# Triangular inverses on both halves of the partitions: even columns below, odd columns above

## The chip, the cores and the metric

The kernel runs on one core of a Trainium2 chip. The metric is the device time of one execution in microseconds (us). Before the change three runs took 2269.09, 2272.14 and 2276.57 us; their median is 2272.14 us. The engines are named TensorE (PE in the profile), VectorE (DVE), ScalarE (ACT), GpSimd (POOL) and SyncE (SP); SyncE issues most transfers here.

## The reference

Two layers of a backbone with three token mixers run over 256 context and 256 latent tokens (512 in all, width 1024). The change lies in the second mixer, the gated DeltaNet, which works by chunks of 64 tokens in two directions over eight heads:

```python
    l_strict = jnp.where(strict, jnp.einsum('bnthd,bnshd->bnhts', k_beta, k) * decay, 0.0)
    eye = jnp.eye(C, dtype=jnp.float32)
    t_inv = lax.linalg.triangular_solve(eye + l_strict, jnp.broadcast_to(eye, l_strict.shape),
                                        left_side=True, lower=True, unit_diagonal=True)
    u = jnp.einsum('bnhts,bnshv->bnthv', t_inv, v_beta)
    w = jnp.einsum('bnhts,bnshd->bnthd', t_inv, k_beta * jnp.exp(g_cum)[..., None])
```

For every chunk, head and direction the inverse of a unit lower triangular matrix is needed before the scan over the chunks can start.

## The kernel before

The tokens lie in four tiles of 128. `schedule()` writes one list of items for the whole program, `settle` shifts some of them by fixed numbers, and every engine walks through that one list and issues its own part of each item in its order. An engine does its items strictly in that order, so an item that waits holds up what stands behind it on the same engine. Semaphores (`done(item, engine)`) tie the engines together.

The DeltaNet of a layer runs as four groups `g` of two heads; with two layers there are eight rounds, numbered 0 to 7 below (`rounds(l, g)`). One round goes like this.

- **Head** (`d1`, `d2`, `dd`, `dt` for each tile): TensorE, VectorE and ScalarE build the decayed triangular matrices. Their 32x32 diagonal blocks, 64 per round (4 tiles x 2 heads x 2 directions x 4 blocks), are staged in SBUF; SyncE writes them to the DRAM scratch `LD` (lines 982 to 990).
- **Solve** (`sol`, lines 1025 to 1062, GpSimd alone): the 64 blocks are read back with one whole block in each of 64 partitions (`SLA`, 1024 numbers each, line 1035), beside them the betas (`SLB`, line 1036). GpSimd multiplies the matrices by beta (line 1040), clears the result `SLY` (line 1041), puts beta on its diagonal (line 1042), and runs 31 steps of forward substitution. Step `j` takes column `j` of the matrix times row `j` of the result, for all rows below (line 1046), and subtracts it (line 1048); it works on `(31-j)*(j+1)` numbers in each partition. Every instruction waits for the one ahead of it (`link`). The result goes to the DRAM scratch `XD` (line 1055) and returns to SBUF as `LAND`, with the rows of the blocks on 128 partitions (line 1061, 2048 runs of 32 numbers).
- **Invert** (`dv`, `dw`, `dx`, `dya`, `dyb`, `dx6`, `dy6`): VectorE waits for the landing and turns the blocks by four STREAM_TRANSPOSEs (`dv`, line 2104, `LANDT<-LAND`); ScalarE distributes them (`dw`, lines 1699 and 1704); TensorE multiplies small matrices (`dx` first) which join the 32x32 blocks into the 64x64 inverses.
- **Scan** (`sk`, `sq`, `st`, `su`, `sa`): the scan over the tiles. It needs the inverses.

The weights stream through four slots of a ring; the dense projections of the other mixers are woven into this list, and TensorE fills the waits of a round with them as far as the list lets it. In the list the head of round `g+1` stands among the invert items of round `g`, so that a solve normally has one scan and its fill to hide behind. In the last group of each layer (rounds 3 and 7) the head of the round stands just ahead of the preceding round's invert. In round 0 and round 4 the solve runs beside the projections and gates at the start of the DeltaNet part.

`SLY` is 128 partitions x 1024 in the work area of this phase; only 64 partitions of `SLA` and `SLY` are used by the solve.

Of the kernel before, what the change touches and what calls it, by code (L numbers as in the profile page):

```python
# [8 lines left out]
ALU = mybir.AluOpType  # L9
# [446 lines left out]
def hybrid_block(nc, x, c, ctx_in, c_ctx, norm_w, ada_w, ada_b, w_in, gla_gate_w2, gla_gate_b, gla_norm_w,  # L456
# [53 lines left out]
    with ExitStack() as stack:  # L510
# [70 lines left out]
        bVN = area(1, 512)  # L581
        bR = bVN
        STGT = bVN[:, 256:512].rearrange("p (s n) -> p s n", s=TT)
        LAND = area(1, TT * P).rearrange("p (s n) -> p s n", s=TT)
        LANDT = O[:, :, D - P:D]
        XN = O[:, :, D - 2 * P:D - P]
# [111 lines left out]
        s_lout = stack.enter_context(nc.semaphore("l_out"))  # L698
        s_lblk = stack.enter_context(nc.semaphore("l_blocks_in"))
        s_xout = stack.enter_context(nc.semaphore("x_blocks_out"))  # L700
        s_land = stack.enter_context(nc.semaphore("x_blocks_in"))
        s_zero = stack.enter_context(nc.semaphore("zeros_set"))

# [254 lines left out]
        def _(sp):  # L958
# [6 lines left out]
            for at, (_, scratch, _, u) in enumerate(sorted(todo, key=lambda t: t[:3])):  # L965
# [9 lines left out]
                elif u[0] == "dg":  # L975
                    l = u[1]
                    sp.wait_ge(*done(u, "act", "bt"))
                    for g in range(4):
                        for r in range(2):
                            sp.dma_start(BD[l, g, :, 2 * r:2 * r + 2].rearrange("t u n -> u t n"),  # L980
                                         BT[r * BH + 2 * g:r * BH + 2 * g + 2, :, :]).then_inc(s_beta, 16)
                else:
                    _, l, g, tt = u
                    sp.wait_ge(*done(u, "dve"))
                    if rounds(l, g):
                        sp.wait_ge(s_lblk, 32 * rounds(l, g))
                    for r, src in ((0, STGT[:, tt, :]), (1, STG[:, tt, 2 * BASE:4 * BASE])):
                        at = (4 * tt + 2 * r) * NBLK * BLOCK_D
                        sp.dma_start(LD[0, at:at + 2 * NBLK * BLOCK_D].rearrange("(u p j) -> p u j", u=2, j=BASE),
                                     src.rearrange("p (u j) -> p u j", u=2)).then_inc(s_lout, 16)  # L990

        @block.gpsimd
        def _(pool):
# [4 lines left out]
            for it in plan:  # L998
# [26 lines left out]
                elif k == "sol":  # L1025
                    _, l, g = it
                    n, q = rounds(l, g), 2 * BASE
                    rows = slice(0, q)
                    a = SLA[rows, :].rearrange("q (i j) -> q i j", i=BASE)
                    y = SLY[rows, :].rearrange("q (i j) -> q i j", i=BASE)  # L1030
                    pool.wait_ge(s_lout, 16 * 2 * TT * (n + 1))
                    pool.wait_ge(s_beta, 128 * (l + 1))
                    if n:
                        pool.wait_ge(*done(("sol", (n - 1) // 4, (n - 1) % 4), "pool"))
                    pool.dma_start(SLA[rows, :], systems(LD)).then_inc(s_lblk, 16)
                    pool.dma_start(SLB[rows, :], BD[l, g].rearrange("t u (b i) -> (t u b) i", i=BASE)).then_inc(s_lblk, 16)
                    pool.wait_ge(s_lblk, 32 * (n + 1))
                    if n:
                        pool.wait_ge(s_xout, 16 * n)
                    pool.tensor_tensor(a, a, bc(SLB[rows, :], 2, [q, BASE, BASE]), ALU.mult)  # L1040
                    link(pool, "pool", pool.memset(SLY[rows, :], 0.0))
                    link(pool, "pool", pool.tensor_copy(SLY[rows, 0:BASE * BASE:BASE + 1], SLB[rows, :]))
                    for j in range(BASE - 1):
                        m, w = BASE - 1 - j, j + 1
                        t = SLT[rows, 0:m * w].rearrange("q (i c) -> q i c", i=m)
                        link(pool, "pool", pool.tensor_tensor(t, a[:, j + 1:BASE, j:j + 1].broadcast_to([q, m, w]),  # L1046
                                                              y[:, j:j + 1, 0:w].broadcast_to([q, m, w]), ALU.mult))
                        ins = pool.tensor_tensor(y[:, j + 1:BASE, 0:w], y[:, j + 1:BASE, 0:w], t, ALU.subtract)  # L1048
                        if j < BASE - 2:
                            link(pool, "pool", ins)  # L1050
                    ins.then_inc(signal(it, "pool"), 1)
                    pool.wait_ge(*done(it, "pool"))
                    if n:
                        pool.wait_ge(s_land, 16 * n)
                    pool.dma_start(systems(XD), SLY[rows, :]).then_inc(s_xout, 16)
                    pool.wait_ge(s_xout, 16 * (n + 1))
                    if g:
                        pool.wait_ge(*done(("dv", l, g - 1), "dve"))
                        pool.wait_ge(*done(("dw", l, g - 1), "act"))
                        pool.wait_ge(*done(("dyb", l, g - 1), "pe"))  # L1060
                    pool.dma_start(LAND[:, :, :].rearrange("p s (u c) -> p (s u) c", c=BASE),
                                   XD[0, :].rearrange("(v p c) -> p v c", p=P, c=BASE)).then_inc(s_land, 16)
                elif k == "norm" and it[1]:
                    l = it[1]
                    pool.wait_ge(*done(("out", l - 1, 7), "dve"))
# [715 lines left out]
        def _(dve):  # L1781
            entered = set()
            V_ = nc.vector
            for it in plan:
# [308 lines left out]
                elif k == "dv":  # L2093
# [4 lines left out]
                    else:  # L2098
                        for tt in tiles(l):
                            dve.wait_ge(*done(("yT", l, 0, tt, 1), "pe"))  # L2100
                        V_.memset(XN, 0.0)
                    dve.wait_ge(s_land, 16 * (rounds(l, g) + 1))
                    for tt in range(TT):
                        ins = V_.transpose(LANDT[:, tt, :], LAND[:, tt, :])  # L2104
                elif k == "dx":
# [182 lines left out]
```

## Time and profile before

| | before |
|---|---|
| runs (median of 3) | 2272.14 us |
| profiled execution: its own time | 2264.7 us |
| profiled execution: span | 2262.9 us |
| TensorE busy | 2144.7 us (95%) |
| VectorE busy | 929.3 us (41%) |
| ScalarE busy | 845.4 us (37%) |
| GpSimd busy | 363.9 us (16%) |
| mean granted clock of TensorE, as a share of full speed | 0.979 |

The profile shows one execution. The time around its span is 1.8 us. A line number such as L1046 is a line of the kernel before; `WORK` stands for all tiles of the work area (`SLA`, `SLY`, `LAND` and others), and `bank` for a PSUM bank. In the timeline the number in brackets is the time that the engine stood idle ahead of the instruction, and behind the arrow stands what ended it. Busy time of a line is a sum over the whole run; what a wait costs is read at its place.

### The profile page before, as it was taken

Reading aid. Unit: us, or ns where it says so; the run is one execution under the profiler, and the core shown is the slowest. Engines: PE = TensorE matmul, PEld = TensorE weight load, DVE = VectorE, ACT = ScalarE, POOL = GpSimd, SP = SyncE. Lnnn points to the kernel's source line nnn. Section 1 sums busy time; section 2 is a strip of 40 time slices with the busy share of each in tenths; the row PEclk is TensorE's granted clock in tenths of the full one; section 3 lists DMA queues with packets and bytes.
Section 4 is the critical chain, followed back from the end, with each engine's and each line's share of the span. In section 5 each row is a group of like instructions: output and inputs, shape, how many; then the busy total and the mean of one; then the engine's idle time right before and its main releaser. Section 6 shows DMA issues by size and latency. Waiting matters only on the chain. (4 is left out here: it accounts for less than half of the span.)

```text
span 2262.9 us, 31475 instructions
## 1 busy us (share of the span) xinstructions
PE 2144.7 (95%) x10970; PEld 1464.3 (65%) x10970; DVE 929.3 (41%) x2271; ACT 845.4 (37%) x2205; POOL 363.9 (16%) x591
## 2 busy tenths in 40 slices
PE   6999899999989999999999999999989978999998
PEld 3667576655555786555674446777576657877687
DVE  2023374757563325433331120236566653343321
ACT  2123263536443224444331112246455443244420
POOL 1000007071542000000000010000734752000000
PEclk8999999999999999999999999999999999999999
DMA  8224412211212022111222333121322222332333
GB/s 287 70 75 142 141 41 63 87 50 53 84 29 66 29 65 87 58 42 44 75 75 74 112 116 113 59 76 40 119 76 69 65 71 69 100 104 74 120 123 120
DMA packets 191420, 190.16 MB, mean 84 GB/s; under 512 B 28559, under 2 KB 185955, under 8 KB 190755
## 3 DMA queue, kind: packets, MB, share of 16 engines
q1 hardware_dynamic: 186048, 171.08, 23.9%
q0 software_dynamic: 3648, 16.72, 2.3%
q8 instruction: 93, 1.52, 0.3%
q10 hardware_dynamic: 1571, 0.34, 0.1%
q14 instruction: 60, 0.49, 0.1%
HBM read 178.62 MB, written 9.50 MB: 83 GB/s over the span
## 5 line engine op out<-in xcount | busy, mean ns | idle before, releaser
L1084 PE MATMUL bank<-hT,ring 128*128 128x512 f32 (+2 forms) x1856 | 718.8, 535 | 3.0 <-DVE hT L1845 1.5
L1084 PEld LDWEIGHTS bank<-hT,ring 128*128 128x128 f32 (+1 forms) x1856 | 332.6, 190 | 257.5 <-issue 240.0
L1084 PE MATMUL bank<-ring,hT 128*128 128x256 f32 (+2 forms) x2112 | 454.2, 370 | 11.6 <-DMA ring<-in_w_in_dram 11.6
L1084 PE MATMUL bank<-WORK 128*128 128x128 f32 (+6 forms) x3056 | 392.9, 287 | 42.0 <-DVE O L2104 17.7
L1084 PEld LDWEIGHTS bank<-ring,hT 128*128 128x128 f32 x2112 | 383.4, 192 | 75.2 <-issue 28.4
L1084 PEld LDWEIGHTS bank<-WORK 128*128 128x128 f32 (+4 forms) x3056 | 322.0, 171 | 145.9 <-issue 123.8
L1084 PE MATMUL bank<-yT,ring 128*128 128x512 f32 (+1 forms) x768 | 272.0, 492 | 0.0
L1084 PEld LDWEIGHTS bank<-yT,ring 128*128 128x128 f32 x768 | 140.4, 192 | 84.5 <-issue 76.0
L1048 POOL TENSOR_TENSOR WORK<-WORK 64x31 f32<-64x31 f32 (+15 forms) x248 | 152.0, 613 | 19.4
L2031 DVE SCALAR_TENSOR_TENSOR WORK<-WORK,CW 128x512 f32<-128x512 f32 (+1 forms) x192 | 147.1, 766 | 2.3
L1046 POOL TENSOR_TENSOR WORK<-WORK 64x31 f32<-64x31 f32 (+15 forms) x248 | 142.3, 574 | 19.5
L1437 ACT ACTIVATE E<-bank 128x512 f32<-128x512 f32 (+1 forms) x84 | 44.9, 535 | 253.5 <-PE bank L1084 253.3
L1072 POOL DMA_DIRECT2D yT<-xs x2 | 1.1, 536 | 808.0 <-DVE MT L1915 808.0
L1084 PE MATMUL bank<-ring,WORK 128*128 128x384 f32 (+1 forms) x272 | 108.4, 536 | 0.0
L1449 ACT ACTIVATE WORK<-bank 128x128 f32<-128x128 f32 (+3 forms) x182 | 47.2, 271 | 133.0 <-PE bank L1084 133.0
L1084 PE MATMUL bank<-MT,ring 128*128 128x512 f32 (+1 forms) x256 | 83.8, 486 | 2.7 <-DVE MT L1915 2.7
L1087 PEld LDWEIGHTS bank<-K,WORK 128*128 128x128 f32 (+1 forms) x506 | 64.9, 145 | 31.5 <-issue 23.8
L1087 PE MATMUL bank<-K,WORK 128*128 128x128 f32 (+1 forms) x506 | 82.9, 282 | 0.0
L1084 PEld LDWEIGHTS bank<-ring,WORK 128*128 128x128 f32 x272 | 50.3, 190 | 37.9 <-issue 22.0
L1084 PEld LDWEIGHTS bank<-MT,ring 128*128 128x128 f32 x256 | 48.5, 190 | 37.2 <-issue 30.1
L1933 DVE SCALAR_TENSOR_TENSOR WORK<-bank,WORK 128x512 f32<-128x512 f32 x16 | 11.1, 692 | 139.2 <-ACT WORK L1439 139.2
L1641 ACT ACTIVATE WORK<-bank 128x512 f32<-128x512 f32 (+1 forms) x48 | 26.8, 559 | 98.1 <-PE bank L1084 98.1
(205 smaller groups left out, 2085.1 us busy)
## 6 DMA issues: line engine op xcount, KB each, us to landing
ring<-in_w_in_dram SPq DMA_DIRECT2D x92, 1024.0 KB, 5.2
ring<-in_ada_w_dram SPq DMA_DIRECT2D x24, 1024.0 KB, 6.0
ring<-in_w_branch_dram SPq DMA_DIRECT2D x24, 1024.0 KB, 5.1
ring<-in_w_out_dram SPq DMA_DIRECT2D x8, 1024.0 KB, 5.0
ring<-in_mla_q_up_dram SPq DMA_DIRECT2D x8, 576.0 KB, 4.6
xs<-yT POOLq DMA_DIRECT2D x2, 2048.0 KB, 10.6
ring<-in_mla_kv_up_dram SPq DMA_DIRECT2D x8, 512.0 KB, 3.7
yT<-xs POOLq DMA_DIRECT2D x2, 2048.0 KB, 9.1
```

What stands on the lines that cost most here:

```text
L1046: link(pool, "pool", pool.tensor_tensor(t, a[:, j + 1:BASE, j:j + 1].broadcast_to([q, m, w]), y[:, j:j + 1, 0:w].broadcast_to([q, m, w]), ...
L1048: ins = pool.tensor_tensor(y[:, j + 1:BASE, 0:w], y[:, j + 1:BASE, 0:w], t, ALU.subtract)
L1072: pool.dma_start(yT[:, :, :], xs[l]).then_inc(s_back, 16)
L1084: return nc.tensor.matmul(o, a, b, start=start, stop=stop, skip_group_check=True)
L1087: return nc.tensor.transpose(o, a, ident)
L1437: link(act, "act", nc.scalar.activation(dst, src, ACT.Abs))
L1449: ins = nc.scalar.activation(MT2[:, c0:c0 + w], ps[:, c0:c0 + w], ACT.Square, accum_out=mS[:, at + i:at + i + 1])
L1641: ins = nc.scalar.activation(PAD[:, 2 * pj + a0:2 * pj + 2, 2:258], ps[:, a0 * LC:T].rearrange("p (s n) -> p s n", n=LC), ACT.Copy)
L1933: ins = V_.scalar_tensor_tensor(LA[:, tt, :], ps[:, :], 0.0, LT1, ALU.min, ALU.subtract)
L2031: ins = V_.scalar_tensor_tensor(acc, src, wv, acc, ALU.mult, ALU.add)
```

## The change

The 64 systems now stand on all 128 partitions: partitions 0 to 63 compute columns 0, 2, 4, ... of each inverse, partitions 64 to 127 columns 1, 3, 5, ... of the same one. Both halves hold the whole matrix and the beta, so `LD` and `BD` are each read twice per round. Row `j` of the result then has `j//2+1` numbers per partition that can be other than zero in place of `j+1`, and a step works on `(31-j)*(j//2+1)` numbers. The clearing of the result, now 128x512, moves ahead of the wait for `LD`. The diagonal is set by two copies, one per half. The result goes out in one transfer of 128 rows of 512 numbers, and returns in two, one per half, each of 2048 runs of 16 numbers, to a landing area `LANDR` in the other half of `SLY`; one VectorE copy ahead of the four transposes puts the even and odd columns side by side into `LAND`. The wait of the return for the preceding round's `dv`, `dw` and `dyb` becomes a wait for its `dv` alone.

```diff
+        LANDR = SLY[:, 512:1024]
...
-                        sp.wait_ge(s_lblk, 32 * rounds(l, g))
+                        sp.wait_ge(s_lblk, 64 * rounds(l, g))
...
-                    rows = slice(0, q)
-                    a = SLA[rows, :].rearrange("q (i j) -> q i j", i=BASE)
-                    y = SLY[rows, :].rearrange("q (i j) -> q i j", i=BASE)
+                    a = SLA.rearrange("q (i j) -> q i j", i=BASE)
+                    y = SLY[:, 0:BASE * BASE // 2].rearrange("q (i k) -> q i k", i=BASE)
+                    if n:
+                        pool.wait_ge(s_xout, 16 * n)
+                    pool.wait_ge(s_beta, 128 * (l + 1))
+                    pool.memset(SLY[:, 0:BASE * BASE // 2], 0.0).then_inc(s_clear, 1)
                     pool.wait_ge(s_lout, 16 * 2 * TT * (n + 1))
-                    pool.wait_ge(s_beta, 128 * (l + 1))
...
-                    pool.dma_start(SLA[rows, :], systems(LD)).then_inc(s_lblk, 16)
-                    pool.dma_start(SLB[rows, :], BD[l, g].rearrange("t u (b i) -> (t u b) i", i=BASE)).then_inc(s_lblk, 16)
-                    pool.wait_ge(s_lblk, 32 * (n + 1))
-                    if n:
-                        pool.wait_ge(s_xout, 16 * n)
-                    pool.tensor_tensor(a, a, bc(SLB[rows, :], 2, [q, BASE, BASE]), ALU.mult)
-                    link(pool, "pool", pool.memset(SLY[rows, :], 0.0))
-                    link(pool, "pool", pool.tensor_copy(SLY[rows, 0:BASE * BASE:BASE + 1], SLB[rows, :]))
+                    for odd in range(2):
+                        rows = slice(odd * q, (odd + 1) * q)
+                        pool.dma_start(SLA[rows, :], systems(LD)).then_inc(s_lblk, 16)
+                        pool.dma_start(SLB[rows, :], BD[l, g].rearrange("t u (b i) -> (t u b) i", i=BASE)).then_inc(s_lblk, 16)
+                    pool.wait_ge(s_lblk, 64 * (n + 1))
+                    pool.wait_ge(s_clear, n + 1)
+                    link(pool, "pool", pool.tensor_tensor(a, a, bc(SLB, 2, [P, BASE, BASE]), ALU.mult))
+                    for odd in range(2):
+                        rows, first = slice(odd * q, (odd + 1) * q), odd * BASE // 2
+                        link(pool, "pool", pool.tensor_copy(SLY[rows, first:BASE * BASE // 2:BASE + 1], SLB[rows, odd:BASE:2]))
                     for j in range(BASE - 1):
-                        m, w = BASE - 1 - j, j + 1
+                        m, w = BASE - 1 - j, j // 2 + 1
...
-                    pool.dma_start(systems(XD), SLY[rows, :]).then_inc(s_xout, 16)
+                    pool.dma_start(XD[0, :].rearrange("(q x) -> q x", q=P), SLY[:, 0:BASE * BASE // 2]).then_inc(s_xout, 16)
                     pool.wait_ge(s_xout, 16 * (n + 1))
-                    if g:
-                        pool.wait_ge(*done(("dv", l, g - 1), "dve"))
-                        pool.wait_ge(*done(("dw", l, g - 1), "act"))
-                        pool.wait_ge(*done(("dyb", l, g - 1), "pe"))
-                    pool.dma_start(LAND[:, :, :].rearrange("p s (u c) -> p (s u) c", c=BASE),
-                                   XD[0, :].rearrange("(v p c) -> p v c", p=P, c=BASE)).then_inc(s_land, 16)
+                    if n:
+                        pool.wait_ge(*done(("dv", (n - 1) // 4, (n - 1) % 4), "dve"))
+                    for odd in range(2):
+                        at = odd * SYSTEMS * BLOCK_D // 2
+                        pool.dma_start(LANDR.rearrange("p (v h c) -> p v h c", h=2, c=BASE // 2)[:, :, odd, :],
+                                       XD[0, at:at + SYSTEMS * BLOCK_D // 2].rearrange("(v p c) -> p v c", p=P, c=BASE // 2)
+                                       ).then_inc(s_land, 16)
...
-                    dve.wait_ge(s_land, 16 * (rounds(l, g) + 1))
+                    dve.wait_ge(s_land, 32 * (rounds(l, g) + 1))
+                    link(dve, "dve", V_.tensor_copy(LAND[:, :, :].rearrange("p s (u k h) -> p (s u) k h", k=BASE // 2, h=2),
+                                                    LANDR.rearrange("p (v h k) -> p v k h", h=2, k=BASE // 2)))
```

How the instructions stand on GpSimd, from the start of a solve, before the change (in these rows the last numbers are the shape, partitions first):

```order
L1035 DMA WORK<-LD 64x1024
L1036 DMA WORK<-BD 64x32
L1040 ISA
L1040 TENSOR_TENSOR WORK<-WORK 64x1024
L1041 MEMSET WORK 64x1024
L1042 COPY WORK<-WORK 64x32
L1046 TENSOR_TENSOR WORK<-WORK 64x31
L1048 TENSOR_TENSOR WORK<-WORK 64x31
L1046 TENSOR_TENSOR WORK<-WORK 64x60
```

The same place after the change, up to the fourth step, and with line numbers of the changed kernel (line 1052 is the product, line 1054 the subtraction):

```order
L1035 MEMSET WORK 128x512
L1041 DMA WORK<-LD 64x1024
L1042 DMA WORK<-BD 64x32
L1041 DMA WORK<-LD 64x1024
L1042 DMA WORK<-BD 64x32
L1045 ISA
L1045 TENSOR_TENSOR WORK<-WORK 128x1024
L1048 COPY WORK<-WORK 64x16 x2
L1052 TENSOR_TENSOR WORK<-WORK 128x31
L1054 TENSOR_TENSOR WORK<-WORK 128x31
L1052 TENSOR_TENSOR WORK<-WORK 128x30
```

The clearing stands ahead of the reads, two reads and one copy are added, and each step has about half the numbers on twice the partitions; the count of step instructions stays at 62.

On VectorE the place is the `dv` item of round 0, first before the change:

```order
L2101 MEMSET O 128x4x128
L2104 STREAM_TRANSPOSE O<-WORK 128x128 x4
L2055 SCALAR_TENSOR_TENSOR WORK<-WORK,RS 128x512
L2090 TENSOR_TENSOR WORK<-bank,WORK 128x256 x2
L2061 SCALAR_TENSOR_TENSOR SQ<-bank,WORK,K 128x128 x8
```

and then after it (line 2113 is the transpose, line 2062 what was line 2055):

```order
L2108 MEMSET O 128x4x128
L2110 COPY WORK<-WORK 128x512
L2113 STREAM_TRANSPOSE O<-WORK 128x128 x4
L2062 SCALAR_TENSOR_TENSOR WORK<-WORK,RS 128x512
L2097 TENSOR_TENSOR WORK<-bank,WORK 128x256 x2
L2068 SCALAR_TENSOR_TENSOR SQ<-bank,WORK,K 128x128 x8
```

One copy stands ahead of the four transposes, in all eight rounds; the order of TensorE, ScalarE and SyncE does not change.

## Rows read from the trace of the kernel before

**Rows 1.** Page, part 1: busy us, share of the span and instructions, TensorE.

```profile
PE 2144.7 (95%) x10970; PEld 1464.3 (65%) x10970; DVE 929.3 (41%) x2271; ACT 845.4 (37%) x2205; POOL 363.9 (16%) x591
```

**Rows 2.** Waits of TensorE: line, releaser, us in total, times, longest us.

```profile
PE bank L1084 <- DVE O L2104: 17.7, 4, 6.2
```

**Rows 3.** Timeline, TensorE: start us, busy us, engine, line, operation, [idle before, releaser].

```profile
433.23 1.13 PE L1084 MATMUL bank<-WORK 128*128 128x128 f32 x8 [0.30 <-DVE WORK L2055]
644.52 0.18 PE L1084 MATMUL bank<-WORK 32*32 32x32 f32 x1 [3.60 <-DVE O L2104]
703.33 0.18 PE L1084 MATMUL bank<-WORK 32*32 32x32 f32 x1 [4.18 <-DVE O L2104]
1651.73 1.38 PE L1084 MATMUL bank<-WORK 128*128 128x128 f32 x5 [5.74 <-DVE WORK L2055]
1832.54 0.18 PE L1084 MATMUL bank<-WORK 32*32 32x32 f32 x1 [3.70 <-DVE O L2104]
1889.26 0.23 PE L1084 MATMUL bank<-WORK 32*32 32x32 f32 x1 [6.22 <-DVE O L2104]
```

**Rows 4.** Timeline, VectorE, turning the landed blocks (line 2104), and what follows.

```profile
528.94 0.69 DVE L2055 SCALAR_TENSOR_TENSOR WORK<-WORK,RS 128x512 f32<-128x512 f32 x1 [0.84 <-ACT RS L1444]
643.53 0.85 DVE L2104 STREAM_TRANSPOSE O<-WORK 128x128 f32<-128x128 f32 x4
702.29 0.89 DVE L2104 STREAM_TRANSPOSE O<-WORK 128x128 f32<-128x128 f32 x4 [8.72 <-DMA WORK<-XD]
1650.12 0.89 DVE L2104 STREAM_TRANSPOSE O<-WORK 128x128 f32<-128x128 f32 x4 [5.71 <-DMA WORK<-XD]
1733.34 0.89 DVE L2104 STREAM_TRANSPOSE O<-WORK 128x128 f32<-128x128 f32 x4 [0.25 <-DMA WORK<-XD]
1888.22 0.89 DVE L2104 STREAM_TRANSPOSE O<-WORK 128x128 f32<-128x128 f32 x4 [9.08 <-DMA WORK<-XD]
```

**Rows 5.** Timeline, GpSimd, the last of the eight solves.

```profile
1833.69 0.53 POOL L1035 DMA_DIRECT2D WORK<-LD  x1 [19.77 <-DMA LD<-WORK]
1837.55 1.90 POOL L1040 TENSOR_TENSOR WORK<-WORK 64x1024 f32<-64x1024 f32 x1 [2.80 <-DMA WORK<-BD]
1839.41 0.94 POOL L1041 MEMSET WORK<- 64x1024 f32 x1
1840.41 0.23 POOL L1042 COPY WORK<-WORK 64x32 f32<-64x32 f32 x1
1840.72 0.24 POOL L1046 TENSOR_TENSOR WORK<-WORK 64x31 f32<-64x31 f32 x1
...
1880.67 0.57 POOL L1055 DMA_DIRECT2D XD<-WORK  x1 [0.29 <-POOL WORK L1048]
1883.85 1.20 POOL L1061 DMA_DIRECT2D WORK<-XD  x1 [2.61 <-DMA XD<-WORK]
```

**Rows 6.** Groups by form, GpSimd: busy us, mean ns of one, idle before.

```profile
L1048 POOL TENSOR_TENSOR WORK<-WORK 64x256 f32<-64x256 f32 x8 | 6.4, 798 | 0.6
L1046 POOL TENSOR_TENSOR WORK<-WORK 64x256 f32<-64x256 f32 x8 | 6.0, 748 | 0.6
L1048 POOL TENSOR_TENSOR WORK<-WORK 64x31 f32<-64x31 f32 x16 | 5.3, 329 | 1.3
L1046 POOL TENSOR_TENSOR WORK<-WORK 64x31 f32<-64x31 f32 x16 | 5.0, 314 | 1.3
L1014 POOL MEMSET WORK<- 128x1024 f32 x2 | 1.9, 954 | 0.1
```

**Rows 7.** Page, part 5: the two lines of the 31 steps.

```profile
L1048 POOL TENSOR_TENSOR WORK<-WORK 64x31 f32<-64x31 f32 (+15 forms) x248 | 152.0, 613 | 19.4
L1046 POOL TENSOR_TENSOR WORK<-WORK 64x31 f32<-64x31 f32 (+15 forms) x248 | 142.3, 574 | 19.5
```

**Rows 8.** One line's instructions: the return of the blocks, us from issue to landing.

```profile
DMA to landing us min/median/max: 4.2/4.5/7.0
```

**Rows 9.** Groups by form, VectorE: a copy of 128x512.

```profile
L2112 DVE COPY WORK<-bank 128x512 f32<-128x512 f32 x8 | 5.5, 684 | 5.0 <-PE bank L1084 5.0
```

More of the change, by code:

```diff
@@ L700, in hybrid_block @@
         s_xout = stack.enter_context(nc.semaphore("x_blocks_out"))
+        s_clear = stack.enter_context(nc.semaphore("y_cleared"))
         s_land = stack.enter_context(nc.semaphore("x_blocks_in"))
@@ L1045, in _ @@
-                        t = SLT[rows, 0:m * w].rearrange("q (i c) -> q i c", i=m)
-                        link(pool, "pool", pool.tensor_tensor(t, a[:, j + 1:BASE, j:j + 1].broadcast_to([q, m, w]),
-                                                              y[:, j:j + 1, 0:w].broadcast_to([q, m, w]), ALU.mult))
+                        m, w = BASE - 1 - j, j // 2 + 1
+                        t = SLT[:, 0:m * w].rearrange("q (i c) -> q i c", i=m)
+                        link(pool, "pool", pool.tensor_tensor(t, a[:, j + 1:BASE, j:j + 1].broadcast_to([P, m, w]),
+                                                              y[:, j:j + 1, 0:w].broadcast_to([P, m, w]), ALU.mult))
@@ L1053, in _ @@
                     if n:
-                        pool.wait_ge(s_land, 16 * n)
-                    pool.dma_start(systems(XD), SLY[rows, :]).then_inc(s_xout, 16)
+                        pool.wait_ge(s_land, 32 * n)
+                    pool.dma_start(XD[0, :].rearrange("(q x) -> q x", q=P), SLY[:, 0:BASE * BASE // 2]).then_inc(s_xout, 16)
                     pool.wait_ge(s_xout, 16 * (n + 1))
-                    if g:
-                        pool.wait_ge(*done(("dv", l, g - 1), "dve"))
-                        pool.wait_ge(*done(("dw", l, g - 1), "act"))
-                        pool.wait_ge(*done(("dyb", l, g - 1), "pe"))
-                    pool.dma_start(LAND[:, :, :].rearrange("p s (u c) -> p (s u) c", c=BASE),
-                                   XD[0, :].rearrange("(v p c) -> p v c", p=P, c=BASE)).then_inc(s_land, 16)
+                    if n:
[5 more added lines that the diff above has]
+                                       ).then_inc(s_land, 16)
                 elif k == "norm" and it[1]:
```

## The prediction

> **What bounds the kernel now.** I read the page's busy times first. TensorE is busy for 2144.7 us, 95% of the span of 2262.9 us [rows 1]; GpSimd, whose work the change shortens, is busy for 16%. So a shorter solve is worth nothing by itself. It is worth only what TensorE stands idle because a solve came late, and all idle time of TensorE together is 118 us. The waits of TensorE name that share: 17.7 us, in four places, ended on the four transposes of line 2104 [rows 2], the first thing that VectorE does with a landed solve.
>
> Then I went through the eight rounds in the timelines of TensorE, VectorE and GpSimd, to see which of them really wait for the solve. VectorE idles ahead of its transposes until the transfer has landed in four rounds: 8.72 us in round 3, 5.71 in round 4, 0.25 in round 5 and 9.08 in round 7 [rows 4]. TensorE stands idle behind three of these: 4.18 us in round 3, 5.74 in round 4 (there it waits for line 2055, the next item behind the blocked transposes on VectorE) and 6.22 in round 7 [rows 3]. In rounds 2 and 6 TensorE also waits for the transposes, 3.60 and 3.70 us [rows 3], but in round 2 they start with no wait for a landing [rows 4]: VectorE is late with its own work (round 6 is alike). A shorter solve gives nothing there, and anything added on VectorE costs. So 4.18 + 5.74 + 6.22 = 16.1 us is all that the change can win.
>
> **The solve, step by step.** The priced example is round 7 [rows 5].
>
> *The 31 steps.* Before, the 31 products handle the sum of (31-j)(j+1) = 5456 numbers per partition, and so do the subtractions. Now it is the sum of (31-j)(j//2+1) = 2856, 2600 fewer on each line. From 31 to 256 numbers a product goes from 314 to 748 ns, a subtraction from 329 to 798 ns [rows 6] (the ends of 16 sizes per line), so a number costs 1.93 and 2.08 ns, and 2600 x 4.01 ns = 10.4 us. The sizes between lie somewhat above that line; reading every new size off all 16 gives 9.5 us, which I take. The 62 dispatches and the waits between them stay. This assumes that 128 partitions cost what 64 do. No row shows a two-input instruction on 128 partitions; the nearest are two clearings of 1024 numbers, 0.94 us on 64 partitions [rows 5] and 954 ns on 128 [rows 6]. They are equal, hence my value. The other end is a doubled price, which is a rival below.
>
> The Trainium skill (GPSIMD Engine Reference, section 3.1) gives about 2.6 cycles per number for a two-input instruction, at 1.2 GHz an estimate of 2.17 ns; by it the steps would save 11.3 us, not 9.5, and the trace's 1.93 and 2.08 ns decide.
>
> *Around the steps.* The clearing leaves the path: -0.94 us [rows 5]; its new place is GpSimd's idle time ahead of the read, 19.77 us in round 7 [rows 5]. The second copy and its wait add 0.31 us (0.23, and 0.08 until the next starts). Two more reads, each issued in 0.53 us, put the last one back by 1.06 us. The multiplication by beta stays at 1.90 us. The outward transfer moves the same bytes: 0.
>
> *The return.* Two issues in place of one: +1.20 us [rows 5]. The runs become half as long and twice as many. From issue to transposes the old return takes 1888.22 - 1883.85 = 4.37 us [rows 4, 5], less its issue 3.17; the outward transfer of the same bytes in 4 KB rows takes 1883.85 - 1880.67 = 3.18, less its issue 2.61. So 2048 short runs cost some 0.56 us, and twice as many another 0.56. The lower bound is 0 (the halves overlap), the upper is a second half as slow as the slowest return, 7.0 us [rows 8], which would add 2.6.
>
> Sum up to the landing: -9.5 - 0.94 + 0.31 + 1.06 + 1.20 + 0.56 = **7.3 us earlier**.
>
> *The copy on VectorE.* A 128x512 copy out of PSUM takes 684 ns [rows 9]; I take 0.7 us with its wait, between 0.5 and 0.9. It comes eight times, and behind it on VectorE wait the transposes, `dw` on ScalarE, `dx` on TensorE and the next `d1` and `dn` items.
>
> The weaker wait of the return is worth 0, because the outward transfer always ended last there: 2.61 us of idle time in round 7 [rows 5]. The longer read count that SyncE waits for before it writes `LD` refers to the preceding round, long landed: 0.
>
> **What reaches TensorE.** Round 3: transposes end 7.3 - 0.7 = 6.6 us earlier; TensorE lacks 4.18, so all 4.18 goes. Round 7: 6.6 against 6.22, so all of it goes, with 0.4 us to spare and 0.7 more because round 6 makes TensorE that much later. Round 4: VectorE reaches its item at 1650.12 - 5.71 = 1644.41, the landing comes near 1642.8, so the wait goes but the copy stays: 5.71 - 0.7 = 5.0. Together 15.4 us.
>
> Against that, the copy is paid where VectorE is what TensorE waits for: round 2, round 6, and round 0, where TensorE already waits 0.30 us for line 2055 behind the transposes [rows 3]. That is 3 x 0.65 = 1.95 us. In round 1 line 2055 idles 0.84 us for ScalarE [rows 4], which covers the copy: 0; in round 5 the same line stands behind ScalarE, and the 0.25 us of waiting [rows 4] go too: 0. What is late next at the three places is TensorE's own queue; no wait of it over 0.3 us follows within 100 us in round 3, so the gain stands.
>
> Net 15.4 - 1.95 = 13.4 us. The profiled execution took 2264.7 us, so it would be 2251.3; it was itself 7.4 us below the median of the runs (2272.14). The same difference from the median gives **2258.7 us**, 0.6% faster.
>
> **Rivals.**
>
> *Slower: the second 64 partitions cost a second pass.* If a two-input instruction on 128 partitions takes twice as long per number, the steps keep their (152.0 + 142.3) / 8 = 36.8 us per solve [rows 7] and only the additions remain: -0.94 + 0.31 + 1.06 + 1.20 + 0.56 = 2.2 us later, with the copy 2.9. Rounds 3, 4 and 7 lose 8.7, round 5 2.4, the three paid copies 1.95: 13 us, 2285 us. It decides from the point at which three gains no longer pay three copies, 3 (x - 0.7) = 1.95, so x = 1.35 us at the landing: the steps must shrink by 1.35 + 2.2 = 3.6 us, or the kernel gets slower. The equal clearings speak against it; that no two-input row has 128 partitions leaves it open.
>
> The Trainium skill (GPSIMD Engine Reference, section 2.1) says that each of eight cores serves 16 partitions of the same instruction; by that rule the pass is one and 2258.7 stands, by this rival it is 2285, and no run here shows it yet.
>
> *Half: the steps shrink by 5 us only*, because the price lies in the instruction and its order of rows rather than in the numbers. The landing comes 2.8 us earlier, 2.1 with the copy: 3 x 2.1 - 1.95 = 4.3 us, 2267.8. For it: the short first step of 31 numbers already takes 0.24 us of which little is per number [rows 5]. Against it: the slopes above.
>
> *Short runs: the return eats it.* With the second half at 7.0 us the landing gains 5.3 in place of 7.3; round 3 still has slack, round 4 loses about 0.4 and round 7 about 0.9: 12.1 us net, 2260. To undo the gain the return would have to grow by some 6 us.
>
> The Trainium skill (DMA: Bandwidth & Descriptors, Specifications) wants at least 512 B per piece for line rate; runs of 128 and of 64 B are both below it, and by the trace the 128 B ones cost 0.56 us in sum.
>
> *Same: TensorE gives the time back.* The waits go, but it then waits for weights or ScalarE a little later; 2270. For it: the dense work is what fills the waits, and its transfers follow TensorE's progress. Against it: after round 3 none of its waits within 100 us is longer than 0.3 us.
>
> **How the numbers follow.** A change under 0.3% cannot be told from none here. Forecast 0.65, the short runs 0.05 (also faster), half 0.12 (a third of it faster by over 0.3%), given back 0.10, second pass 0.08. Faster: 0.65 + 0.05 + 0.04 = 0.74, less 0.02 for noise, 0.72; same 0.20; slower 0.08. The range: below, all 16.1 us and the 3 us by which the lowest run lies under the median, some 2253, and 2251 if the copy is cheaper; above, the half case and the given-back case, 2270. Beyond it lies the slower case.
>
> **What would show it.** After the change line 1052 and line 1054 should be busy some 110 and 110 us in place of the two lines' 142.3 and 152.0 [rows 7]; the transposes should idle under 1 us in rounds 3, 4 and 7, and TensorE no more than 1 us at these three; in rounds 2 and 6 its waits should grow to 4.3 us. Wrong would be: steps at 128 partitions as long as before, or a second return that lands over 3 us behind the first, or the idle time of TensorE unchanged in sum.

## The result, and the profile after

The changed kernel took 2248.53 us (median of 4 runs, 2245.55 to 2251.67) beside 2271.07 us (median of 4, 2269.09 to 2276.57) for the kernel before: a ratio of 0.9897, with a 95% interval of 0.9875 to 0.992. That is 22.5 us less, by the interval 18 to 28 us. The forecast was 13.4 us less and a range that ended at 2251.0: the sign and the places were right, the size was too small. The profiled execution took 2247.8 us with a span of 2246.0, the one before 2264.7 with 2262.9, so this pair shows 16.9 us.

Part 1 of the page answers [rows 1]: TensorE does the same work, GpSimd has 74 us less.

```profile
PE 2143.8 (95%) x10970; PEld 1464.0 (65%) x10970; DVE 914.8 (41%) x2279; ACT 845.9 (38%) x2205; POOL 290.1 (13%) x623
```

Part 5 of the page, the two lines of the steps, answers [rows 7], where their sums were 142.3 and 152.0 us (the columns are busy us, mean ns of one | idle us before).

```profile
L1054 POOL TENSOR_TENSOR WORK<-WORK 128x126 f32<-128x126 f32 (+22 forms) x248 | 105.4, 425 | 19.4
L1052 POOL TENSOR_TENSOR WORK<-WORK 128x126 f32<-128x126 f32 (+22 forms) x248 | 98.5, 397 | 19.5
```

Together they shrank by 90.4 us, 11.3 per solve. Groups of GpSimd by form settle whether 128 partitions cost more than 64. After:

```profile
L1054 POOL TENSOR_TENSOR WORK<-WORK 128x110 f32<-128x110 f32 x16 | 7.8, 490 | 1.3
L1052 POOL TENSOR_TENSOR WORK<-WORK 128x110 f32<-128x110 f32 x16 | 7.3, 458 | 1.3
L1052 POOL TENSOR_TENSOR WORK<-WORK 128x31 f32<-128x31 f32 x8 | 2.5, 314 | 0.6
```

and before, the nearest size on 64 partitions:

```profile
L1048 POOL TENSOR_TENSOR WORK<-WORK 64x112 f32<-64x112 f32 x16 | 7.8, 491 | 1.3
L1046 POOL TENSOR_TENSOR WORK<-WORK 64x112 f32<-64x112 f32 x16 | 7.8, 490 | 1.3
```

31 numbers take 314 ns on 128 partitions as on 64 [rows 6], and 110 take no more than 112 did. The second half is free.

The last solve, to be laid beside [rows 5]: timeline of GpSimd after.

```profile
1827.76 0.55 POOL L1041 DMA_DIRECT2D WORK<-LD  x1 [31.04 <-DMA LD<-WORK]
...
1833.00 1.91 POOL L1045 TENSOR_TENSOR WORK<-WORK 128x1024 f32<-128x1024 f32 x1 [3.13 <-DMA WORK<-BD]
1834.97 0.47 POOL L1048 COPY WORK<-WORK 64x16 f32<-64x16 f32 x2
1835.52 0.25 POOL L1052 TENSOR_TENSOR WORK<-WORK 128x31 f32<-128x31 f32 x1
...
1865.68 0.61 POOL L1061 DMA_DIRECT2D XD<-WORK  x1 [0.30 <-POOL WORK L1054]
1870.12 2.31 POOL L1067 DMA_DIRECT2D WORK<-XD  x2 [3.83 <-DMA XD<-WORK]
```

VectorE, the new copy (line 2110) and the transposes (2113), rounds 2, 3, 4 and 7:

```profile
647.65 0.39 DVE L2110 COPY WORK<-WORK 128x512 f32<-128x512 f32 x1
648.08 0.89 DVE L2113 STREAM_TRANSPOSE O<-WORK 128x128 f32<-128x128 f32 x4
...
698.60 0.43 DVE L2110 COPY WORK<-WORK 128x512 f32<-128x512 f32 x1 [0.31 <-DMA WORK<-XD]
699.07 0.89 DVE L2113 STREAM_TRANSPOSE O<-WORK 128x128 f32<-128x128 f32 x4
...
1643.77 0.36 DVE L2110 COPY WORK<-WORK 128x512 f32<-128x512 f32 x1
...
1875.31 0.43 DVE L2110 COPY WORK<-WORK 128x512 f32<-128x512 f32 x1 [1.60 <-DMA WORK<-XD]
1875.78 0.89 DVE L2113 STREAM_TRANSPOSE O<-WORK 128x128 f32<-128x128 f32 x4
```

The waits of 8.72, 5.71 and 9.08 us for a landing [rows 4] are 0.31, none and 1.60. TensorE at the same rounds, beside [rows 3]:

```profile
649.12 0.23 PE L1091 MATMUL bank<-WORK 32*32 32x32 f32 x1 [4.08 <-DVE O L2113]
703.81 0.21 PE L1091 MATMUL bank<-WORK 32*32 32x32 f32 x1
1645.78 0.82 PE L1091 MATMUL bank<-WORK 128*128 128x128 f32 x5 [0.34 <-DVE WORK L2062]
1827.10 0.23 PE L1091 MATMUL bank<-WORK 32*32 32x32 f32 x1 [4.17 <-DVE O L2113]
1877.53 0.21 PE L1091 MATMUL bank<-WORK 32*32 32x32 f32 x1
```

No wait is left in rounds 3 and 7, 0.34 us in round 4; in rounds 2 and 6 the waits grew from 3.60 and 3.70 to 4.08 and 4.17. The prediction described all of this, except that it wanted the landing waits under 1 us and round 7 keeps 1.60. But measured between fixed marks of TensorE's timeline around each round, more time went than the waits held. The marks are the same instructions in both kernels:

| round, marks (before; after) | before | after | gone | its wait [rows 3] | of what is gone, busy time |
|---|---|---|---|---|---|
| 3: 687.21 to 828.08; 691.94 to 827.53 | 140.87 | 135.59 | 5.28 | 4.18 | 1.45 |
| 4: 1590.99 to 1677.95; 1590.72 to 1671.00 | 86.96 | 80.28 | 6.68 | 5.74 | 0.51 |
| 7: 1863.60 to 1920.67; 1858.26 to 1906.28 | 57.07 | 48.02 | 9.05 | 6.22 | 2.74 |

Together 21.0 us, where 15.4 had been forecast. The last column is TensorE's busy time between the marks, before less after: 133.68 less 132.23, 76.95 less 76.44 and 50.26 less 47.52. For round 7 these are the two windows, first before, then after (columns: window, us, PE busy us (instructions), granted clock, DMA share, GB/s):

```profile
1863.60:1920.67 57.07, 50.26 (x477) 0.94 0.27 84
1858.26:1906.28 48.02, 47.52 (x477) 1.00 0.32 100
```

So 16.3 of the 21.0 us are idle time, and 4.7 us are the same work done in less time. (In round 3 the end mark stands behind a wait for weights in both kernels, 3.01 and 3.36 us.) Shorter windows over round 7 show the clock. Before:

```profile
1880.00:1885.00 5.00, 3.04 (x15) 1.00 0.24 52
1885.00:1890.00 5.00, 0.74 (x55) 0.83 0.22 52
1890.00:1895.00 5.00, 5.00 (x44) 0.50 0.01 3
```

After:

```profile
1880.00:1885.00 5.00, 5.00 (x98) 1.00 0.05 13
1885.00:1890.00 5.00, 5.00 (x82) 1.00 0.58 200
1890.00:1895.00 5.00, 5.00 (x53) 1.00 0.71 210
```

Before, the clock stood at 2.4 GHz when the wait began and fell to half of it, 1.2 GHz, in the last microsecond of the wait, and the next work ran at half; after, neither happens.

```profile
1888.00:1889.00 1.00, 0.00 (x0) 0.64 0.00 0
```

Two theories were set up. **Theory A:** a wait of TensorE costs its own length and then more, because the work behind it runs at the lower clock. **Theory B:** a wait costs its length, and the missing time (5.6 us between the marks, 9.1 in the medians) comes from somewhere else (an earlier transfer, another order of arrival, chance).

### The profile page after: what moved, and what is told of

It is laid out like the page before. It is cut to its first block and busy times, and to the rows that moved or that the text cites. A ratio compares the mean times of both kernels' runs of the same rounds, so it can differ in the third digit from the quotient of the medians.

```text
span 2246.0 us, 31517 instructions
## 1 busy us (share of the span) xinstructions
PE 2143.8 (95%) x10970; PEld 1464.0 (65%) x10970; DVE 914.8 (41%) x2279; ACT 845.9 (38%) x2205; POOL 290.1 (13%) x623
## 5 line engine op out<-in xcount | busy, mean ns | idle before, releaser
L2038 DVE SCALAR_TENSOR_TENSOR WORK<-WORK,CW 128x512 f32<-128x512 f32 (+1 forms) x192 | 137.8, 718 | 2.3
L1054 POOL TENSOR_TENSOR WORK<-WORK 128x126 f32<-128x126 f32 (+22 forms) x248 | 105.4, 425 | 19.4
L1052 POOL TENSOR_TENSOR WORK<-WORK 128x126 f32<-128x126 f32 (+22 forms) x248 | 98.5, 397 | 19.5
```

Of the source, the lines that this page charges most:

```text
L2038: ins = V_.scalar_tensor_tensor(acc, src, wv, acc, ALU.mult, ALU.add)
```

## The experiments

### Filling the waits of the kernel before

The first way to separate the two is to keep the slow solve and take only the idleness away: in rounds 3, 4 and 7 TensorE gets matmuls whose products nobody uses.

```diff
+                    if it == ("d2", 1, 1, 0):
+                        for _ in range(22):
+                            mm(ps[:, 0:256], hT[:, 0, 0:P], hT[:, 1, 0:256])
...
                 elif k == "dx":
                     _, l, g = it
+                    for _ in range({(0, 3): 16, (1, 3): 24}.get((l, g), 0)):
+                        mm(ps[:, 0:256], hT[:, 0, 0:P], hT[:, 1, 0:256])
```

> The kernel before, with matmuls that nobody reads put where TensorE stood idle for the solve: 16 in round 3, 22 in round 4, 24 in round 7 (128x256, about 0.23 us each, so some 3.6, 5.0 and 5.4 us of the 4.18, 5.74 and 6.22 us). They are computed into a bank that is overwritten afterwards. Nothing is faster and nothing is waited for less. Theory A (an idle stretch of TensorE is followed by time at the lower granted clock, so a stall costs more than its own length): time falls by 3 to 7 us against the kernel before, and the stretches at half clock behind rounds 3, 4 and 7 go. Theory B (a stall costs its own length, the extra gain of the change came from elsewhere): time stays within 1 us of before, or rises by up to 1 us.

Measured: 2273.01 us against 2269.9, a ratio of 1.0009 (1.0 to 1.0018). By the total it decides nothing, because the fill was sized wrongly: each matmul of the program shows as two records, and the 24 of round 7 lasted 10.52 us where a wait of 6.22 was to be filled. Its trace is more telling. From 1875 to 1895 the granted clock is 1.00 throughout, and round 7 takes 58.50 us between its marks (1871.49 to 1929.99): 10.44 more than the changed kernel needs with no wait and no fill (about 48.06), which is the fill itself. So a filled wait leaves nothing behind, where the empty one cost 9.0. The fill was then halved: 8, 12 and 13 matmuls.

> The kernel before, with matmuls on data at hand put into TensorE's three waits for the solve: 8 of 128x256 in round 3 (wait 4.18 us), 12 in round 4 (5.74), 13 in round 7 (6.22); from e1_fill each shows as two records of about 0.22 us, so they last some 3.5, 5.3 and 5.7 us and end within the waits. Their products are used by nothing. The solve stays as long as before. Theory A (a wait of TensorE costs more than its length, because the granted clock falls behind it): the waits are filled, no clock under 0.95 follows them (before: 0.83 and 0.50 from 1885 to 1895), and the time falls by 3 to 7 us although nothing arrives earlier. Theory B (the waits cost their length, the missing 8 us lie elsewhere): the time stays within 2 us of before.

Measured: 2267.59 us (12 runs) against 2271.67 (23 runs), 0.9979 (0.9968 to 0.999), so 4.1 us faster (2 to 7). Against the marks the landings of rounds 3 and 7 came 0.5 and 0.2 us later than before; that of round 4 came 1.5 us earlier. The windows of round 7:

```profile
1880.00:1885.00 5.00, 5.00 (x25) 1.00 0.25 56
1885.00:1890.00 5.00, 4.26 (x80) 1.00 0.23 52
1890.00:1895.00 5.00, 5.00 (x55) 1.00 0.01 3
```

Between the marks round 3 lost 0.69 us (688.67 to 828.85), round 4 1.55 (1591.96 to 1677.37) and round 7 2.54 (1862.94 to 1917.47), 4.8 together, though waits of 1.12 and 0.74 us were left in rounds 3 and 7. This is Theory A's own share, measured without the change: 15.4 forecast and 4.8 make 20.2, where the change took 21.0. The 1.55 of round 4 may be in part its earlier landing; the 3.2 of rounds 3 and 7 can't be.

### Making the solve late again

The opposite: in the changed kernel, seven linked clearings of the matrix ahead of the outgoing transfer of round 7 alone.

```diff
                     pool.wait_ge(*done(it, "pool"))
+                    for _ in range(7 if (l, g) == (1, 3) else 0):
+                        link(pool, "pool", pool.memset(SLA[:, :], 0.0))
```

> The changed kernel, with seven clearings of a used-up 128x1024 area (about 1.03 us each with their waits) on GpSimd between the last step and the outward transfer of round 7 alone: the landing of that round comes 7.2 us later. TensorE had some 0.8 us to spare there, so it idles about 6.4 us, as before the change. Theory A (idle is followed by half clock): the stretch from the end of the scan of round 6 to the end of the scan of round 7 grows by 8.5 to 10 us, with a stretch at half clock behind the stall, and the whole run by about the same. Theory B (own length only): both grow by 6.0 to 6.8 us.

Measured: 2255.48 us, 6.9 above the 2248.53 of the change, which was measured apart from it. TensorE's wait in round 7 and the windows behind it:

```profile
1883.70 0.23 PE L1093 MATMUL bank<-WORK 32*32 32x32 f32 x1 [4.79 <-DVE O L2115]
```

```profile
1880.00:1885.00 5.00, 1.30 (x65) 0.61 0.16 30
1885.00:1890.00 5.00, 5.00 (x47) 0.71 0.01 3
1890.00:1895.00 5.00, 5.00 (x103) 1.00 0.49 161
```

The round grew to 54.73 us (1859.57 to 1914.30): 6.7 more for a wait of 4.79, with the lower clock back. The wait was not the 6.4 us expected, since GpSimd waited a shorter time for the outgoing transfer here (2.41 us in place of 3.83), and the growth of 6.7 lies in Theory B's 6.0 to 6.8. But those were reckoned for a wait of 6.4; what speaks for A is that the round grew by 1.9 us more than the wait that it got. The same with three clearings:

> The change, with three clearings of 128x1024 (about 0.95 us each and a wait) ahead of the outgoing transfer of round 7 alone: the landing is about 3 us later, TensorE waits 1 to 2 us there in place of none (with seven it was 4.79 us and the time rose by 6.9). Theory A: the time rises by the wait plus up to 1 us of lower clock, 1 to 3 us; Theory B: by the wait alone, 1 to 2 us. The two are told apart by the granted clock of 1880 to 1890: under 0.95 for A, 1.00 for B.

Measured: 2257.39 us, 7.6 above the change measured beside it (2249.81); the ratio to before is 0.9938 (0.9921 to 0.9956). The wait was 3.54 us, not 1 to 2: beside the clearings, the solve stood 1.1 us later against the mark than in the change, and GpSimd waited 4.53 us for the outgoing transfer in place of 3.83. Both theories' sums were missed with it. The round took 53.35 us (1860.02 to 1913.37), 5.3 more than without a wait, and the clock from 1880 to 1890 was 0.87 and 0.79. So the round supports Theory A. The total is 2 us above even that; its four runs lie between 2252.27 and 2259.95. In the profiled one (2254.85) 3.0 us more than in the change went far ahead of round 7, between the marks 827.59 and 1593.80 (766.21 us; 763.19 in the change), and e1_fill (766.09, the old solve) and e4_half (766.22, the new one) show the same; why is open.

### What the new copy costs, and whether more speed would help

Without the VectorE copy, the returns going straight to where the transposes read; the order of the columns is then not restored:

```diff
...
-                        pool.dma_start(LANDR.rearrange("p (v h c) -> p v h c", h=2, c=BASE // 2)[:, :, odd, :],
+                        pool.dma_start(LAND[:, :, :].rearrange("p s (u h c) -> p (s u) h c", h=2, c=BASE // 2)[:, :, odd, :],
...
-                    link(dve, "dve", V_.tensor_copy(LAND[:, :, :].rearrange("p s (u k h) -> p (s u) k h", k=BASE // 2, h=2),
-                                                    LANDR.rearrange("p (v h k) -> p v k h", h=2, k=BASE // 2)))
```

> The changed kernel without the copy on VectorE: the return lands in the place that the transposes read, with the columns of a block in the order even, odd (that is the part that is left out: the order is not restored). The old waits of the return for dw and dyb are kept. My prediction priced the copy at 0.65 us in rounds 0, 2 and 6 and 0.7 in round 4, 2.6 us in all. Rival, from the trace after the change, where the copy takes 0.42 us and only rounds 2 and 6 have TensorE waiting for VectorE: 1 us or less, the same time within the noise.

Measured: 2244.28 us, 0.9884 of before (0.987 to 0.9898). That is 4.3 us below the change's 2248.53, more than either sum, but the intervals of the two ratios overlap, so the total settles nothing. The waits in rounds 2 and 6 are exactly those of before:

```profile
650.18 0.23 PE L1093 MATMUL bank<-WORK 32*32 32x32 f32 x1 [3.60 <-DVE O L2113]
...
1825.82 0.18 PE L1093 MATMUL bank<-WORK 32*32 32x32 f32 x1 [3.70 <-DVE O L2113]
```

So the copy adds 0.48 and 0.47 us to these two waits.

Then the change with half of its steps left out:

```diff
-                    for j in range(BASE - 1):
+                    for j in range(16, BASE - 1):
```

> The changed kernel with only the last 15 of the 31 steps (steps 0 to 15 are left out, so the inverses are not complete): the landing comes another 13 us or so earlier in every round. If the solve no longer ends TensorE's waits, as the trace after the change says, the time stays the same within 1.5 us. Rival: some of the gain is still hidden behind the solve (round 7 idles 1.60 us on VectorE), then 2 to 5 us faster.

Measured: 2251.15 us, 0.991 (0.9894 to 0.9926), no faster than the change. Round 7 takes 48.06 us (1862.27 to 1910.33) beside 48.02. The solve has left TensorE's path there, and a shorter one wins nothing that these runs can show.

### The change again, and attempts to beat it

> The change itself again, in five rounds, as the reference for the kernels of this call. Both theories: 2246 to 2251 us, 0.987 to 0.992 of before.

Measured: 2249.81 us, 0.9907 (0.9894 to 0.9919).

The two waits that are left, in rounds 2 and 6, come from the head of the next round standing ahead of the transposes on VectorE. The first attempt weaves that head in:

```diff
-            elif g == 1:
-                out += qk + weave(weave(invert(l, g), kv), head(l, 2), early, phase=(-1.0,))
-            elif g == 2:
-                n = len(early) // 2
-                out += qk + weave(head(l, 3), early[:n]) + weave(invert(l, g), kv, early[n:])
+            elif g in (1, 2):
+                out += qk + weave(weave(invert(l, g), kv), head(l, g + 1), early, phase=(-1.0,))
```

> The change, and in rounds 2 and 6 the head of the next round woven into the invert items as it already is in rounds 1 and 5, in place of standing ahead of them. Aims at the two waits that the change leaves on the transposes (4.08 and 4.17 us) and the lower clock behind them. Theory A: the waits go, with the clock behind them: 8 to 12 us below the change, 2237 to 2241. Theory B: their length alone: 2240 to 2243. Rival: the later head makes the solve of rounds 3 and 7 late again by as much as it moves, and the time is 2248 or more.

Measured: 2266.43 us, 0.9981 (0.9973 to 0.999): 16.6 above the change, so the rival held. The waits on the transposes in rounds 2 and 6 went, and the next rounds paid:

```profile
708.52 0.23 PE L1088 MATMUL bank<-WORK 32*32 32x32 f32 x1 [11.54 <-DVE O L2110]
...
1893.37 0.23 PE L1088 MATMUL bank<-WORK 32*32 32x32 f32 x1 [18.43 <-DVE O L2110]
```

The second attempt leaves the head where it is, gives round 2 more real work ahead of its wait, and in round 6 moves the distribution on ScalarE behind an item that it holds up:

```diff
-AHEAD = {('yT', 1, 0): 0, ...
+AHEAD = {('dw', 1, 2): -4, ('yT', 1, 0): 0, ...
...
                 n = len(early) // 2
-                out += qk + weave(head(l, 3), early[:n]) + weave(invert(l, g), kv, early[n:])
+                early = mine[:len(early) + 2 * (l == 0)]
+                k = n + 2 * (l == 0)
+                out += qk + weave(head(l, 3), early[:n]) + early[n:k] + weave(invert(l, g), kv, early[k:])
```

> The change, with the list moved at two places that its trace points to. Round 2: two more pieces of the gate projection (1.88 us each) stand ahead of the products dx, which now wait 4.08 us for the transposes; round 3 has 4.0 us of slack for them (its transposes end at 700.62, its dx starts at 704.60). Round 6: the distribution dw on ScalarE moves behind the item whose activation it holds up (line 1624 stands behind dw, VectorE idles 4.54 us for it and TensorE 4.81). Theory A: in round 2 the wait falls to under 0.5 us and the clock behind it stays up, 4 to 7 us won; in round 6 the 4.81 goes, but round 7 has only 0.85 us of slack (1877.36 to 1878.21), so some 4 us come back there; 2242 to 2246 us together. Theory B (a wait costs its length alone): 4 us in round 2 and 0.9 in round 6, 2245 us. Rival: the fill missing later in round 2 opens another wait, and the time stays at 2249 to 2250.

Measured: 2253.59 us, 0.9925 (0.9907 to 0.9942), some 4 above the change, so the rival held here too, and its 2249 to 2250 was still too low. The wait of 4.08 in round 2 fell to 0.64, but 5.47 us appeared in round 3; the 4.81 of round 6 fell to 0.62, and 3.38 appeared in round 7:

```profile
650.79 0.18 PE L1093 MATMUL bank<-WORK 32*32 32x32 f32 x1 [0.64 <-DVE O L2115]
...
703.09 0.23 PE L1093 MATMUL bank<-WORK 32*32 32x32 f32 x1 [5.47 <-DVE O L2115]
...
1878.83 0.23 PE L1093 MATMUL bank<-WORK 32*32 32x32 f32 x1 [3.38 <-DVE O L2115]
```

Work taken from between the start of a solve and its landing is missing there. The last pair asks for the clock alone, with unused matmuls in the waits that the change leaves:

```diff
                 elif k == "dx":
                     _, l, g = it
+                    for _ in range(9 if g == 2 else 0):
+                        mm(ps[:, 0:256], hT[:, 0, 0:P], hT[:, 1, 0:256])
...
                 elif k == "dya":
                     _, l, g = it
+                    for _ in range(10 if (l, g) == (1, 2) else 0):
+                        mm(ps[:, 0:256], hT[:, 0, 0:P], hT[:, 1, 0:256])
```

> The change, with unused matmuls of 128x256 put into the waits that it leaves in rounds 2 and 6: 9 ahead of dx in both (waits of 4.08 and 4.18 us), 10 ahead of dya in round 6 (4.81 us). Nothing arrives earlier. Theory A: the granted clock from 600 to 690 and from 1750 to 1860 rises from 0.94 to 0.97 or more and the time falls by 1 to 5 us against the change (2245 to 2249 us). Theory B: the time stays at 2249 to 2251.

Measured: 2249.49 us, 0.9907 (0.989 to 0.9924), by the total Theory B's number. The trace divides it. From 600 to 690 and from 1750 to 1860 the clock rose from 0.94 to 1.00:

```profile
600.00:690.00 90.00, 83.19 (x578) 1.00 0.17 50
...
1750.00:1860.00 110.00, 101.60 (x719) 1.00 0.26 75
1860.00:1925.00 65.00, 61.38 (x552) 0.97 0.30 90
```

The stretch of rounds 2 and 3 (631.14 to 821.00) shortened to 189.86 us from the 193.51 of the change (634.74 to 828.25); but round 7 then waited 3.15 us, for TensorE came to it sooner than the solve, and took 52.79 in place of 48.10. With the fill in round 2 alone:

```diff
+                    for _ in range(9 if (l, g) == (0, 2) else 0):
+                        mm(ps[:, 0:256], hT[:, 0, 0:P], hT[:, 1, 0:256])
```

> The change, with the nine unused matmuls of e8_fill26 ahead of dx in round 2 alone (a wait of 4.08 us); round 6 is as in the change, since there the fill of e8_fill26 put 3.15 us of wait in front of dx of round 7. Theory A: the granted clock from 600 to 690 is 0.99 or more in place of 0.94, the stretch from the products of round 2 to the weights behind round 3 (634.74 to 828.25 in e5_after, 193.51 us) takes 189 to 191 us, as in e8_fill26 (631.14 to 821.00, 189.86), and the median falls to 2245 to 2248 us. Theory B: 193 to 194 us for the stretch, 2249 to 2251 us.

Measured: 2246.07 us against 2269.15, 0.9898 (0.9879 to 0.9916). The stretch took 189.97 us (634.35 to 824.32), as Theory A said; without it, it is 192.8 to 193.8 in five executions that have the wait. The whole run can't be told from the change (0.9897 and 0.9907), so no version here is shown to beat it.

## Why the prediction was right in kind and wrong in size

**The steps.** Forecast 9.5 us less per solve, assuming that 128 partitions cost what 64 do. The assumption held (490 and 458 ns for 110 numbers beside 491 and 490 for 112), and the rival of a second pass, which ended slower, fell with it; so did the half case. The two lines fell to 105.4 and 98.5, not to some 110 each: 11.3 us per solve in busy time, in the priced round 7 39.95 to 30.16 us from first step to outgoing transfer, 9.8. The Trainium skill's 2.6 cycles (GPSIMD Engine Reference, section 3.1) had given 11.3 as an estimate, which is the mean over the eight solves.

**The landing.** Forecast 7.3 us earlier, measured 6.98 in round 7 (1827.76 to 1875.31 in place of 1833.69 to 1888.22). Term by term, by the rows above and [rows 4, 5]:

| term | forecast | measured |
|---|---|---|
| two more reads (issue to multiplication 3.86, now 5.24) | +1.06 | +1.38 |
| clearing away, second copy (3.17, now 2.52) | -0.63 | -0.65 |
| 31 steps (39.95, now 30.16) | -9.5 | -9.79 |
| outward transfer (3.18, now 4.44) | 0 | +1.26 |
| return (4.37, now 5.19) | +1.76 | +0.82 |

The two large misses in it cancel. The outgoing one is scatter: from issue to landing this transfer took 2.9 to 3.9 us in the eight rounds before (median 2.9) and takes 2.4 to 6.2 now (median 3.4), so no price of twice as many rows of half the length is shown. In the return, the second half overlaps the first more than I had added. The rival in which short runs eat the gain did not happen: one half took up to 7.5 us to land (7.0 before), but in rounds where nothing waited for it.

**The copy.** Forecast 0.7 us with its wait, by a copy out of PSUM [rows 9]; measured 0.43, and 0.47 until the transposes start (698.60 to 699.07). That row was the wrong neighbour, as PSUM was its source. The Trainium skill (VectorE: DVE Perf Modes, "Why PSUM operands drop a tier") puts an fp32 operation that reads PSUM at the single rate, and its table above that section an fp32 copy within SBUF at the double one; 684 and 430 ns agree. The copy shows in rounds 2 and 6 alone, 0.61 us (57.48 to 58.09 between 629.73 and 687.21, now 633.85 and 691.94) and 0.5 us (the wait of 3.70, now 4.17), not in round 0, where the wait of 0.30 us is 0.20: 1.1 us for the forecast 1.95.

**What reaches TensorE: this step failed.** It said that in round 3 "all 4.18 goes", in round 7 all 6.22 and in round 4 5.0, 15.4 in all, and of the three waits that 16.1 us "is all that the change can win". So it priced each wait at its own length and put what a wait does to the work behind it at nothing. That also set the lower end of the range. The waits went, nothing came back later (the rival of time given back fell), and yet 5.28, 6.68 and 9.05 us went, 21.0. Filling the old waits with unused work, with no earlier landing in rounds 3 and 7, saved 4.8 us at the same marks and 4.1 in the total; leaving them late cost 6.7 us for a wait of 4.79 and 5.3 for one of 3.54. A wait carries a surcharge, and what stands beside it in the windows is the granted clock of the work behind it. The rows were there before the forecast; I had read the clock only as a mean of the run. It is 0.979 in both profiled executions, but that was a high value for the kernel before: the 23 runs of it measured beside the repetition lie between 0.972 and 0.977, and the eight of the changed kernel between 0.976 and 0.980.

Summed: the 21.0 us, less 0.6 in round 2 and 1.6 between the marks of rounds 4 and 7 (185.65 us before; 187.26 now, of which 0.5 is the copy's wait, while TensorE's busy time grew by 1.75 in sum), leave 18.8. The same stretch takes 185.57 and 185.63 us in the two fills of the kernel before, and 187.08 to 187.18 in three more executions with the new solve and the copy, so it is not chance. Another 1.8 us went at a place that the prediction did not have in view, the end of the program: from the issue of the last output transfer to the end of the span three kernels with the old solve take 6.21 or 6.22 us, and ten with the new one 4.39 to 4.42. Why is open, but that part of the gain comes from no wait for a solve: for it Theory B holds. Together 20.6 us, within both intervals (18 to 28, and 18 to 24 in the repetition); the 1 to 2 us up to the medians' 22 are not accounted for.

The profiled pair shows 16.9, mostly because TensorE was 4.1 us later already at 273.96 (269.87 before), ahead of the first solve, with a mean granted clock of 0.94 up to there in place of 0.96. The kernel of e1_fill, which has the old solve, was as late there (273.83, also 0.94), so the old solve can be late too; but e1b_fill was not (269.73), and all ten executions with the new solve lie between 271.25 and 275.86. Whether the change has a part in this is not shown.

## What to carry to other kernels

Price a wait of a nearly full TensorE at its length and then look at the granted clock in short windows behind it; if it falls there, the work behind the wait is part of its price, here 1.6 to 2.8 us in round 7 for waits of 3.15 to 18.43 us. Moving a wait is not removing it: work that is taken from between a solve's start and its landing reappears as a wait at the landing. And on GpSimd, filling idle partitions with half of the work each took its 2600 numbers per line off the time at no extra price, here 11.3 of 36.8 us per solve. Of the 25.5 us left, some 12.4 are the 2856 numbers that remain (an estimate, at 11.3 us for 2600); the others did not shrink with the numbers.

## What the runs showed of the hardware that was not expected

The surcharge does not grow with the wait. Round 7 takes 48.02 to 48.10 us between its marks in five executions with no wait there (the change twice, e3_nocopy, e4_half and e9_fill2). With a wait:

| kernel | marks | length | wait | beyond 48.06 + wait | work at 0.50 behind the wait |
|---|---|---|---|---|---|
| e8_fill26 | 1852.72 to 1905.51 | 52.79 | 3.15 | 1.6 | 3.4 |
| e7_order | 1856.11 to 1910.22 | 54.11 | 3.38 | 2.7 | 5.8 |
| e2_late3 | 1860.02 to 1913.37 | 53.35 | 3.54 | 1.8 | 3.4 |
| e2_late7 | 1859.57 to 1914.30 | 54.73 | 4.79 | 1.9 | 4.2 |
| before | 1863.60 to 1920.67 | 57.07 | 6.22 | 2.8 | 5.9 |
| e6_weave | 1855.41 to 1924.04 | 68.63 | 18.43 | 2.1 | 4.5 |

A wait of 18.43 us costs hardly more beyond itself than one of 3.15. The last column, read from windows of 1 us, is how long TensorE worked at a granted clock of 0.50 (1.2 GHz) before it rose again. Half of it is 1.7 to 2.9 us, in every row within 0.3 us of the surcharge: so the surcharge is what the work at half clock loses, and it varies with the length of that stretch. Why this is 3.4 us in one kernel and 5.9 in another no run here shows. The Trainium skill (TensorE: Matmul & The Clock Gate, section "What's actually happening") describes an engine that is held at half its clock after it has been idle; the granted 0.50 behind the wait of before agrees, and so does the 1.00 where the wait was filled.
